# Gate sums of an adaLN layer: from GpSimd's elementwise adds to 32-column products on TensorE

## The chip, the cores and the metric

One Trainium2 chip, all 8 cores. Each core computes one block of 128 tokens of the output, and redoes the part of the earlier tokens that its block needs, so all cores run the same program on different data and do not talk to each other. The metric is the device time of the slowest core in microseconds: 402.31 us, the median of 3 runs (401.95 to 402.67).

## The reference, cut to what matters

A decoder layer with sliding-window attention and an mLSTM branch. A conditioning vector c makes three rows of 1024 numbers, shift, scale and gate; the first two change the input of the layer, the third weighs its output:

```python
mod = jax.nn.silu(c) @ w_ada[l] + b_ada[l]
shift, scale, gate = jnp.split(mod, 3, axis=-1)
h = rmsnorm(x, norm_w[l]) * (1.0 + scale[:, None, :]) + shift[:, None, :]
proj = h @ w_in[l]
...
merged = jax.nn.sigmoid(ga) * y_att + jax.nn.sigmoid(gm) * y_m
x = x + gate[:, None, :] * (merged @ w_out[l])
return rmsnorm(x, final_norm_w)
```

The change touches only `gate`: for each of the 1024 output channels, the sum over 1024 rows of silu(c) times w_ada, plus b_ada. It is the same for all tokens and is used in the last step alone.

## The kernel before, in words

The program is written engine by engine (SyncE, called SP here, starts most DMAs; TensorE, ScalarE, GpSimd and VectorE compute), each engine's instructions stand in the order of the source, and semaphores are waited for by hand. Weights come in chunks of 1024 x 512 numbers, four DMAs of 512 KB each, into a ring of eight 8 KB slots: chunks take the lower four slots and the upper four in turn. ScalarE makes the rounded high part of a chunk (`split_high`, line 363), VectorE the rest (`split_low`, line 369), and TensorE multiplies in three passes (`passes`, lines 453 to 455).

The gate's part of w_ada is the chunk `adag`: four DMAs of 1 MB (line 387) into the lower four slots. Each tile holds 128 partitions x 8 row groups x 256 channels. GpSimd's `gate_sums(q)` (lines 1161 to 1173) multiplies tile q by silu(c), halves it three times by adds, and adds the 256 results of each partition to `gate_acc`, whose row 0 was loaded with b_ada. Late in the program TensorE sums `gate_acc` over its partitions with a product against a matrix of ones (line 778), and VectorE copies the result (line 1687).

The next chunk in the lower slots is `kv`, the weights of attention's keys and values. Its four loads (line 389) wait on SP until `gate_sums(q)` has freed slot q. SP's queue is in order: behind them stand the loads of `aq0` (which wait until `key_tile(7)` has used chunk `k1`), those of `aq1` (until the products of `kv` have run), and then the reloads of x (line 398), which wait for the product `kvp`.

Around that place TensorE's order is: `key_tile(4)`, `key_query(0)` (line 544), `key_tile(5)`, `key_query(1)`, `key_tile(6)`, the first half of `key_tile(7)`, `key_query(2)`, its second half, then `kvo` and `kvp` with chunk `kv`, `key_query(3)`, `aq0`, `aq1`. VectorE's order is: the angles of the rotary embedding (lines 1420 to 1434), `decay_scores(0)` (line 1399), `sum_scores(0)` (line 1407), `convolve_key(4)` (lines 1296 to 1303), and so on. GpSimd's four `mask_own(h)` (line 1159), each of which ScalarE's decays of head h wait for, stand between the gate sums.

Of the kernel before, what the change touches and what calls it, by code (L numbers as in the profile page):

```python
# [25 lines left out]
MH = 4  # L26
# [36 lines left out]

ADA_STEPS = KT + 1

GATE_STEPS = 5
# [34 lines left out]
def token_use(name):  # L101
# [32 lines left out]
    [name for name, banks in BANK_USES if b in banks and name not in TOKEN_CHUNKS and name != "mods"])}  # L134


def build(nc, x, weights, ada, vec_pack, row_pack, selectors, w_gates, positions, sinks, inv_freq, b_gate, final_w, out):
    with ExitStack() as ctx:
# [14 lines left out]
        def own(name, shape, dt=F32):  # L153
            return place(name, shape, dt, region(4 * int(np.prod(shape[1:]))))
# [91 lines left out]
        ones_r = own("ones_r", [P, P], F32R)  # L246
# [54 lines left out]
        def wide(name):  # L301
# [17 lines left out]
        (ones_made, zeros_made, wg_step, c_ready, x_squared, x_root, x_normed, xt_act, xt_dve, acc_made, mod_full, mod_step,  # L319
         h_made, h_hi_made, h_lo_made, ho_made, own_made, acc_zeroed) = (sem(n) for n in (  # L320
             "ones_made", "zeros_made", "wg_step", "c_ready", "x_squared", "x_root", "x_normed", "xt_act", "xt_dve", "acc_made",
# [15 lines left out]
        gate_stepped, gate_ready, ga_made, gm_made, att_hi_made, att_ready, y_att_made = (  # L337
            sem(n) for n in ("gate_stepped", "gate_ready", "ga_made", "gm_made", "att_hi_made", "att_ready", "y_att_made"))
# [36 lines left out]
        def _(sp):  # L375
            def load(name, first=0, last=UNITS):
                for q in range(first, last):
                    s = slot_of(name, q)
                    before = earlier(name)[-1] if earlier(name) else None
                    if name == "mq0":  # L380
                        sp.wait_ge(mod_full, UNITS + q + 1)
                    elif before == "adag":
                        sp.wait_ge(gate_stepped, GATE_STEPS * (q + 1))
                    elif before is not None:
                        sp.wait_ge(slot_free[s], token_use(before) + 1)
                    if name == "adag":
# [62 lines left out]
        def _(pe):  # L449
# [154 lines left out]

            def turn_tiles(name, src, first, banks=1):
                emptied(pe, name)
                for b in range(banks):
                    for j in range(4):
                        n = first + 4 * b + j
                        ins = pe.transpose(bank(BANKS[name][b])[:, j * P:(j + 1) * P], src[:, n * P:(n + 1) * P], ident)  # L610
                    filled(ins, name, b)
# [33 lines left out]
            pe.wait_ge(wg_step, 6)  # L645
# [50 lines left out]
            key_query(0)  # L696
            key_tile(5, 1, "k1")
# [78 lines left out]
            pe.wait_ge(gate_stepped, UNITS * GATE_STEPS)  # L776
            for half in range(2):
                filled(pe.matmul(bank(BANKS["gate"][half]), ones[:, :], gate_acc[:, half * HALF:(half + 1) * HALF], start=True, stop=True), "gate", half)
# [351 lines left out]
        def _(pool):  # L1130
            pool.memset(gate_acc[:, :], 0.0).then_inc(acc_zeroed, 1)
            pool.memset(ones[:, :], 1.0).then_inc(ones_made, 1)
            pool.memset(neg_half[:, :], -0.5).then_inc(ones_made, 1)
            pool.wait_ge(ones_made, 2)
# [26 lines left out]
            def gate_sums(q):  # L1161

                s = slot_of("adag", q)
                tile = ada_tile[s]
                a = gate_acc[:, q * 2 * P:(q + 1) * 2 * P]
                pool.wait_ge(slot_loaded[s], 16 * (slot_use("adag") + 1))
                pool.tensor_tensor(tile[:, :, :], tile[:, :, :], silu_c[:, :, None].broadcast_to([P, KT, 2 * P]), ALU.mult).then_inc(gate_stepped, 1)
                for step in range(GATE_STEPS - 2):
                    n = KT >> (step + 1)
                    pool.wait_ge(gate_stepped, GATE_STEPS * q + step + 1)  # L1170
                    pool.tensor_tensor(tile[:, 0:n, :], tile[:, 0:n, :], tile[:, n:2 * n, :], ALU.add).then_inc(gate_stepped, 1)
                pool.wait_ge(gate_stepped, GATE_STEPS * (q + 1) - 1)
                pool.tensor_tensor(a, a, tile[:, 0, :], ALU.add).then_inc(gate_stepped, 1)

            pool.wait_ge(bg_loaded, 16)
            mask_own(0)
            gate_sums(0)
            mask_own(1)
            gate_sums(1)
            gate_sums(2)  # L1180
            mask_own(2)
            gate_sums(3)
            mask_own(3)
# [26 lines left out]
        def _(dve):  # L1210
            dve.wait_ge(ones_made, 1)
            dve.tensor_copy(ones_r[:, :], ones[:, :]).then_inc(wg_step, 1)
# [38 lines left out]
            dve.wait_ge(cols_loaded, 16)  # L1251
            norm_x(0)
# [28 lines left out]
            dve.wait_ge(wg_step, 2)  # L1281
            for part in range(2):
                dve.tensor_copy(w_g[:, :, 32 * part:32 * part + MH], w_gf[:, :, MH * part:MH * (part + 1)]).then_inc(wg_step, 1)
            dve.wait_ge(wg_step, 4)
# [154 lines left out]
            sum_scores(0)  # L1439
            convolve_key(4)  # L1440
# [366 lines left out]
```

## Time and profile before

| | |
|---|---|
| median of 3 runs | 402.31 us |
| the profiled execution's own time | 404.2 us |
| its span on the slowest core (core 4) | 402.3 us |
| spans of the 8 cores | 390.9 to 402.3 us |
| busy: TensorE, VectorE, ScalarE, GpSimd | 351.6, 297.5, 247.9, 55.5 us |
| moved by DMA | 75.69 MB, mean 188 GB/s |

The span is the time from the first to the last instruction of one core; the execution's own time has what lies around it too. A busy share is an average over stages. The start of the program (to about 37 us) loads x and waits for it, the middle is a row of products, and the last 20 us are a chain of small steps. What is bound by what is read for each stage from the windows, the waits and the timelines.

### The profile page before, as it was taken

What the parts mean: (1) busy time and instruction counts of PE and PEld (TensorE: products, weight loads), DVE (VectorE), ACT (ScalarE), POOL (GpSimd) and SP (SyncE); (2) the same over time, 40 slices, a digit from 0 to 9 for tenths busy, and PEclk for the clock granted to TensorE, in tenths of its full rate; (3) what the DMA queues carried; (4) which work ended last, traced back from release to release, by engine and by line L of the source; (5) the groups of instructions that cost most, each with busy time, mean ns of one, the idle gap of its engine ahead of it and who ended that gap; (6) DMA issues with size and microseconds to landing.
All of it is one profiled execution on the core that took longest, in us unless ns stands there. A gap on an engine that the chain in (4) does not pass through costs nothing.

```text
span 402.3 us, 4978 instructions; the slowest of 8 cores (390.9 to 402.3 us)
## 1 busy us (share of the span) xinstructions
PE 351.6 (87%) x1802; PEld 293.1 (73%) x1802; DVE 297.5 (74%) x458; ACT 247.9 (62%) x363; POOL 55.5 (14%) x59
## 2 busy tenths in 40 slices
PE   0595989998599999999788869999999999987882
PEld 0584768777597888878666648888888888975672
DVE  0789998647459998789977796474776655968975
ACT  3583557244455737978547796696897646659531
POOL 1420000300000979920000000000000000010000
PEclk9998999999979999999989989999999999999998
DMA  7999953005809211157999876236438854999701
GB/s 186 328 322 259 334 176 105 0 2 160 253 13 288 125 52 54 53 147 238 277 269 268 246 281 210 78 132 210 144 119 266 297 209 171 295 307 338 258 0 53
DMA packets 27634, 75.69 MB, mean 188 GB/s; under 512 B 2901, under 2 KB 11093, under 8 KB 26074
## 3 DMA queue, kind: packets, MB, share of 16 engines
q1 hardware_dynamic: 27322, 74.85, 58.7%
q10 hardware_dynamic: 288, 0.52, 0.4%
q8 instruction: 14, 0.23, 0.2%
q14 instruction: 10, 0.08, 0.1%
HBM read 74.84 MB, written 0.52 MB: 187 GB/s over the span
## 4 chain that ended last, share of the span: by engine, by line
PE 55%; DVE 14%; issue 11%; DMA 10%; SPq 6%; ACT 2%; POOL 1%; DVEq 0%; POOLq 0%; ACTq 0%
PE pp L453 14%; PE pp L454 14%; PE pp L455 14%; DMA raw<-weights 7%; SPq L398 4%; PE pp L513 4%; DMA x_in<-x 3%; DVE acc L1226 3%; PE pp L544 3%; DVE keys L1303 2%; PE pp L574 2%; DVE w_lo L369 2%; DVE x_lo L1507 1%; SPq L389 1%; DVE ht_lo L1265 1%
## 5 line engine op out<-in xcount | busy, mean ns | idle before, releaser
L369 DVE TENSOR_TENSOR w_lo<-raw,w_hi 128x1024 fp32r<-128x1024 f32 x88 | 103.1, 1221 | 16.2 <-ACT w_hi L363 15.1
L363 ACT ACTIVATE w_hi<-raw 128x1024 fp32r<-128x1024 f32 x88 | 88.7, 1052 | 30.3 <-DMA raw<-weights 29.2
L453 PE MATMUL pp<-ht_hi,w_hi 128*128 128x512 f32 x128 | 52.2, 408 | 6.7 <-DVE ht_lo L1265 6.6
L453 PE MATMUL pp<-w_hi,ho_hi 128*128 128x512 f32 x104 | 43.5, 418 | 10.1 <-DVE w_lo L369 9.9
L454 PE MATMUL pp<-ht_lo,w_hi 128*128 128x512 f32 x128 | 50.5, 395 | 0.0
L455 PE MATMUL pp<-ht_hi,w_lo 128*128 128x512 f32 x128 | 50.4, 394 | 0.0
L454 PE MATMUL pp<-w_lo,ho_hi 128*128 128x512 f32 x104 | 42.5, 408 | 0.0
L455 PE MATMUL pp<-w_hi,ho_lo 128*128 128x512 f32 x104 | 42.2, 405 | 0.0
L453 PEld LDWEIGHTS pp<-ht_hi,w_hi 128*128 128x128 f32 x128 | 24.4, 191 | 13.1 <-issue 8.3
L453 PEld LDWEIGHTS pp<-w_hi,ho_hi 128*128 128x128 f32 x104 | 20.1, 194 | 17.9 <-issue 9.3
L1303 DVE SCALAR_TENSOR_TENSOR keys<-pp,vec,keys 128x1021 f32<-128x1021 f32 (+2 forms) x24 | 30.8, 1282 | 0.9
L455 PEld LDWEIGHTS pp<-ht_hi,w_lo 128*128 128x128 f32 x128 | 24.4, 191 | 5.3
L454 PEld LDWEIGHTS pp<-ht_lo,w_hi 128*128 128x128 f32 x128 | 24.5, 192 | 4.6
L453 PE MATMUL pp<-at_hi,x_hi 128*128 128x512 f32 x64 | 25.4, 397 | 0.2 <-DVE x_lo L1507 0.2
L470 PE MATMUL pp<-vec,x_in 128*128 128x128 f32 x64 | 12.1, 368 | 15.3 <-DVE x_in L1234 15.3
L454 PE MATMUL pp<-at_lo,x_hi 128*128 128x512 f32 x64 | 24.9, 390 | 0.0
L455 PE MATMUL pp<-at_hi,x_lo 128*128 128x512 f32 x64 | 24.9, 390 | 0.0
L455 PEld LDWEIGHTS pp<-w_hi,ho_lo 128*128 128x128 f32 x104 | 20.4, 196 | 5.0
L837 ACT ACTIVATE xt<-xt,shift,scale 128x512 f32<-128x512 f32 x16 | 12.9, 808 | 17.2 <-DVE scale L1247 17.1
L454 PEld LDWEIGHTS pp<-w_lo,ho_hi 128*128 128x128 f32 x104 | 20.4, 196 | 4.3
L513 PE MATMUL pp<-h_own,raw 128*128 128x132 f32 x128 | 18.0, 309 | 5.4 <-ACTq L870 4.2
L470 PEld LDWEIGHTS pp<-vec,x_in 128*128 128x128 f32 x64 | 11.1, 199 | 15.9 <-issue 12.4
(253 smaller groups left out, 713.8 us busy)
## 6 DMA issues: line engine op xcount, KB each, us to landing
raw<-weights SPq DMA_DIRECT2D x96, 512.0 KB, 6.0
ada_tile<-ada SPq DMA_DIRECT2D x12, 1024.0 KB, 11.1
x_in<-x SPq DMA_DIRECT2D x8, 512.0 KB, 13.3
x<-x SPq DMA_DIRECT2D x8, 512.0 KB, 11.9
aside_raw<-weights SPq DMA_DIRECT2D x4, 512.0 KB, 7.2
fin_w<-final_w SPq DMA_DIRECT2D x1, 512.0 KB, 6.1
res<-x SPq DMA_DIRECT2D x1, 512.0 KB, 7.6
vec<-vec_pack ACTq DMA_DIRECT2D x1, 256.0 KB, 4.3
```

The source lines that it names most:

```text
L363: act.activation(w_hi[s][:, :, :], raw[s][:, :, :], ACT.Copy).then_inc(hi_made, 1)
L369: dve.tensor_tensor(w_lo[s][:, :, :], raw[s][:, :, :], w_hi[s][:, :, :].bitcast(F32), ALU.subtract).then_inc(lo_made, 1)
L398: sp.dma_start(x2[:, :, n, :], x_v[:, n, :].rearrange("p (d c) -> p d c", c=P)).then_inc(x_loaded[n], 16)
L453: pe.matmul(o, lh, rh, start=first, stop=False)
L454: pe.matmul(o, lh, rl, start=False, stop=False)
L455: return pe.matmul(o, ll, rh, start=False, stop=last)
L470: ins = pe.transpose(bank(BANKS[f"xt{n}"][half])[:, j * P:(j + 1) * P], x_in[:, n, (4 * half + j) * P:(4 * half + j + 1) * P], ident)
L513: ins = pe.matmul(bank(BANKS[name][tile])[:, 0:LEAD + P], raw[s][:, k % 2, w], h_own[:, k, :], start=(k == 0), stop=(k == KT - 1))
L544: ins = pe.matmul(bank(BANKS[name][n // 4])[:, (n % 4) * P:(n % 4 + 1) * P], keys[:, h % 2, f, n * P:(n + 1) * P], query[:, 2 * h + f, :], ...
L837: act.activation(h, h, ACT.Identity, scale=scale[:, k:k + 1], bias=shift[:, k:k + 1]).then_inc(h_made, 1)
L1226: ins = dve.scalar_tensor_tensor(out=a, in0=ada_tile[s][:, k, :], scalar=silu_c[:, k:k + 1], in1=a, op0=ALU.mult, op1=ALU.add)
L1303: dve.scalar_tensor_tensor(out=k[:, late:], in0=wide(f"key{c}")[:, 0:S - late], scalar=col(V_CK, 4 * c + j), in1=k[:, late:], op0=ALU.mult ...
```

## The change

TensorE makes the gate's sums, right behind `key_query(0)`. VectorE spreads silu(c) once to 32 equal columns for each of the 8 row groups (`c_wide`). For each tile q, eight products multiply a row group's 256 channels with 32 such columns. Product n writes to the output partitions 32 (n mod 4) to 32 (n mod 4) + 31, so that four products in a row go to four column groups of the array, and the next four add to them. The 32 rows of a group are equal. VectorE adds the 128 x 1024 result to `gate_acc` behind `sum_scores(0)`, and the late product takes one row of each group with a matrix `pick` that has ones in rows 0, 32, 64 and 96. The sums use banks 6 and 7, between `m_bc`/`g_col` and `s1`. SP's loads of `kv` wait for the new products instead of GpSimd's adds. GpSimd keeps its four `mask_own` and makes `pick` at the start; a copy of the ones that nothing used is gone.

```diff
-GATE_STEPS = 5
+GROUP = 32
+GROUPS = P // GROUP
...
-              ("mq11", (2, 3)), ("row_m", (6,)), ("key4", (4, 5)), ("g_col", (7,)), ("m_bc", (6,)), ("s0", (2, 3)), ("key5", (0, 1)), ("s1", (6, 7)), ("key6", (4, 5)), ("key7", (2, 3)), ("s2", (6, 7)),
+              ("mq11", (2, 3)), ("row_m", (6,)), ("key4", (4, 5)), ("g_col", (7,)), ("m_bc", (6,)), ("s0", (2, 3)), ("gsum", (6, 7)), ("key5", (0, 1)), ("s1", (6, 7)), ("key6", (4, 5)), ("key7", (2, 3)), ("s2", (6, 7)),
...
                     elif before == "adag":
-                        sp.wait_ge(gate_stepped, GATE_STEPS * (q + 1))
+                        sp.wait_ge(gate_summed, q + 1)
...
+            def gate_sums():
+                emptied(pe, "gsum")
+                pe.wait_ge(c_spread, 1)
+                for q in range(UNITS):
+                    s = slot_of("adag", q)
+                    pe.wait_ge(slot_loaded[s], 16 * (slot_use("adag") + 1))
+                    o = slice((q % 2) * 2 * P, (q % 2 + 1) * 2 * P)
+                    for turn in range(KT // GROUPS):
+                        for g in range(GROUPS):
+                            n = GROUPS * turn + g
+                            ins = pe.matmul(pp[GROUP * g:GROUP * (g + 1), 6 + q // 2, o], c_wide[:, n, :], ada_tile[s][:, n, :],
+                                            start=(turn == 0), stop=(turn == KT // GROUPS - 1))
+                    ins.then_inc(gate_summed, 1)
...
             key_query(0)
+            gate_sums()
             key_tile(5, 1, "k1")
...
-            pe.wait_ge(gate_stepped, UNITS * GATE_STEPS)
+            pe.wait_ge(picked, GROUPS + 1)
+            pe.wait_ge(gate_moved, 1)
             for half in range(2):
-                filled(pe.matmul(bank(BANKS["gate"][half]), ones[:, :], gate_acc[:, half * HALF:(half + 1) * HALF], start=True, stop=True), "gate", half)
+                filled(pe.matmul(bank(BANKS["gate"][half]), pick[:, :], gate_acc[:, half * HALF:(half + 1) * HALF], start=True, stop=True), "gate", half)
...
+            pool.memset(pick[:, :], 0.0).then_inc(picked, 1)
+            pool.wait_ge(picked, 1)
+            for g in range(GROUPS):
+                pool.memset(pick[GROUP * g:GROUP * g + 1, :], 1.0).then_inc(picked, 1)
+            pool.wait_ge(picked, GROUPS + 1)
...
-            pool.wait_ge(bg_loaded, 16)
-            mask_own(0)
-            gate_sums(0)
-            mask_own(1)
-            gate_sums(1)
-            gate_sums(2)
-            mask_own(2)
-            gate_sums(3)
-            mask_own(3)
+            for h in range(MH):
+                mask_own(h)
...
-            dve.wait_ge(ones_made, 1)
-            dve.tensor_copy(ones_r[:, :], ones[:, :]).then_inc(wg_step, 1)
...
             dve.wait_ge(cols_loaded, 16)
+            dve.tensor_copy(c_wide[:, :, :], silu_c[:, :, None].broadcast_to([P, KT, GROUP])).then_inc(c_spread, 1)
...
             sum_scores(0)
+            dve.wait_ge(gate_summed, UNITS)
+            dve.wait_ge(bg_loaded, 16)
+            dve.tensor_tensor(gate_acc[:, :], pp[:, 6:8, :].rearrange("p b c -> p (b c)"), gate_acc[:, :], ALU.add).then_inc(gate_moved, 1)
+            dve.wait_ge(gate_moved, 1)
+            for b in BANKS["gsum"]:
+                dve.nop().then_inc(bank_free[b], 1)
             convolve_key(4)
```

The order of TensorE behind `key_query(0)` (line 544 before, 547 after): `query` and `keys` are its operands, `w_hi`, `w_lo` and `ht` those of `key_tile(5)`. Before:

```order
L544 MATMUL pp<-query,keys 128x128 [waits q_ready,key_ready,bank_free3,bank_free2]
L544 MATMUL pp<-query,keys 128x128 x15
L453 MATMUL pp<-ht_hi,w_hi_133 128x512 [waits lo_made,bank_free1,bank_free0]
L454 MATMUL pp<-ht_lo,w_hi_133 128x512
L455 MATMUL pp<-ht_hi,w_lo_125 128x512
```

And now:

```order
L547 MATMUL pp<-query,keys 128x128 [waits q_ready,key_ready,bank_free3,bank_free2]
L547 MATMUL pp<-query,keys 128x128 x15
L619 MATMUL pp<-ada_tile_140,c_wide 32x256 [waits c_spread,slot_loaded0,bank_free7,bank_free6]
L619 MATMUL pp<-ada_tile_140,c_wide 32x256 x7
L619 MATMUL pp<-ada_tile_141,c_wide 32x256 [waits slot_loaded1]
L619 MATMUL pp<-ada_tile_141,c_wide 32x256 x7
L619 MATMUL pp<-ada_tile_142,c_wide 32x256 [waits slot_loaded2]
L619 MATMUL pp<-ada_tile_142,c_wide 32x256 x7
L619 MATMUL pp<-ada_tile_143,c_wide 32x256 [waits slot_loaded3]
L619 MATMUL pp<-ada_tile_143,c_wide 32x256 x7
L456 MATMUL pp<-ht_hi,w_hi_133 128x512 [waits lo_made,bank_free1,bank_free0]
L457 MATMUL pp<-ht_lo,w_hi_133 128x512
```

The 32 new products stand between `key_query(0)` and `key_tile(5)`; nothing else of TensorE's order has moved. VectorE at the same place (`at_f` is written by `decay_scores`, `nq_sum` by `sum_scores`, `keys` by `convolve_key(4)`), before:

```order
L1399 SCALAR_TENSOR_TENSOR at_f<-pp,dec_174 128x4x128 [waits dec_ready,bank_full2]
L1399 SCALAR_TENSOR_TENSOR at_f<-pp,dec_175 128x4x128 [waits at_made,dec_ready,bank_full3]
L1407 TENSOR_REDUCE nq_sum<-at_f 128x128 [waits at_made]
L1296 TENSOR_TENSOR pp<-pp,vec 128x7x3 [waits key_tapped]
L1303 SCALAR_TENSOR_TENSOR keys<-pp,vec,keys 128x1021 [waits key_masked]
```

And now:

```order
L1402 SCALAR_TENSOR_TENSOR at_f<-pp,dec_174 128x4x128 [waits dec_ready,bank_full2]
L1402 SCALAR_TENSOR_TENSOR at_f<-pp,dec_175 128x4x128 [waits at_made,dec_ready,bank_full3]
L1410 TENSOR_REDUCE nq_sum<-at_f 128x128 [waits at_made]
L1445 TENSOR_TENSOR gate_acc<-pp,gate_acc 128x1024 [waits bg_loaded,gate_summed]
L1299 TENSOR_TENSOR pp<-pp,vec 128x7x3 [waits gate_moved,key_tapped]
L1306 SCALAR_TENSOR_TENSOR keys<-pp,vec,keys 128x1021 [waits key_masked]
```

One add of 1024 channels from the banks stands ahead of `convolve_key(4)`, and waits for the last of TensorE's new products. SP's queue keeps its order; the four loads of `kv` behind `adag` (slots 113 to 116 here) wait for another semaphore, those of `aq0` (117 on) for the same as before:

```order
L392 DMA raw_113<-weights 128x1024 [waits gate_summed]
L392 DMA raw_114<-weights 128x1024 [waits gate_summed]
L392 DMA raw_115<-weights 128x1024 [waits gate_summed]
L392 DMA raw_116<-weights 128x1024 [waits gate_summed]
L392 DMA raw_117<-weights 128x1024 [waits slot_free4]
```

Before, the first four of these waited for `gate_stepped`, which GpSimd counted up.

## Rows read from the trace of the kernel before

**Rows 1.** The page: the span, and the busy time of each engine.

```profile
span 402.3 us, 4978 instructions; the slowest of 8 cores (390.9 to 402.3 us)
PE 351.6 (87%) x1802; PEld 293.1 (73%) x1802; DVE 297.5 (74%) x458; ACT 247.9 (62%) x363; POOL 55.5 (14%) x59
```

**Rows 2.** Windows: length, busy PE PEld DVE ACT POOL, clock, DMA, GB/s.

```profile
134.00:135.00 1.00, 1.00 (x12) 1.00 (x11) 1.00 (x1) 1.00 (x1) 1.00 (x1) 1.00 0.00 0
...
131.00:174.00 43.00, 43.00 (x240) 37.38 (x239) 36.30 (x36) 30.14 (x51) 38.23 (x24) 1.00 0.18 64
174.00:197.00 23.00, 22.86 (x116) 18.98 (x115) 21.19 (x28) 15.67 (x23) 0.00 (x0) 1.00 0.81 242
```

**Rows 3.** SP's waits, in total: who waits for whom, us, times, longest.

```profile
SPq L389 <- POOL gate_acc L1173: 50.4, 4, 19.3
```

**Rows 4.** SP's timeline from 90 us: start, length, instructions.

```profile
140.97 47.88 SPq L389 DMA_DIRECT2D raw<-weights  x12
188.89 6.60 SPq L398 DMA_DIRECT2D x<-x  x3
```

**Rows 5.** TensorE's timeline: key_query(0), key_tile(5), kvp's last, then its waits.

```profile
133.42 3.73 PE L544 MATMUL pp<-query,keys 128*128 128x128 f32 x32
136.91 0.48 PE L453 MATMUL pp<-ht_hi,w_hi 128*128 128x512 f32 x1
...
151.40 0.48 PE L453 MATMUL pp<-ht_hi,w_hi 128*128 128x512 f32 x1
...
188.10 0.39 PE L455 MATMUL pp<-w_hi,ht_lo 128*128 128x512 f32 x1
...
199.99 0.47 PE L453 MATMUL pp<-w_hi,ho_hi 128*128 128x512 f32 x1 [2.32 <-DVE w_lo L369]
...
209.65 1.06 PE L726 MATMUL pp<-vec,q_rot 128*128 128x128 f32 x8 [0.97 <-DVE q_rot L1478]
...
221.11 0.47 PE L453 MATMUL pp<-w_hi,ho_hi 128*128 128x512 f32 x1 [1.15 <-DVE w_lo L369]
...
226.15 0.50 PE L453 MATMUL pp<-w_hi,ho_hi 128*128 128x512 f32 x1 [2.00 <-DVE w_lo L369]
...
238.28 0.47 PE L453 MATMUL pp<-w_hi,ho_hi 128*128 128x512 f32 x1 [3.19 <-DVE w_lo L369]
```

**Rows 6.** Products on half the array's rows: their forms, two calls, one call.

```profile
L553 PE MATMUL pp<-k_t,q_t x32: 376/376/480, 217.0 to 263.9; 64*128 64x256 f32 x32
...
216.99 2.96 PE L553 MATMUL pp<-k_t,q_t 64*128 64x256 f32 x16
...
246.46 1.99 PE L553 MATMUL pp<-k_t,q_t 64*128 64x256 f32 x8
```

**Rows 7.** Windows of those products alone: two calls, then one call.

```profile
218.10:218.50 0.40, 0.40 (x6) 0.40 (x6) 1.00 0.83 287
247.20:247.60 0.40, 0.40 (x3) 0.35 (x2) 1.00 1.09 379
```

**Rows 8.** VectorE's timeline: gate_sum, then the angles to convolve_key(4), and key_query(2).

```profile
87.51 1.22 DVE L1326 TENSOR_TENSOR gate_sum<-pp,gate_low 36x1024 f32<-36x1024 f32 x1 [5.58 <-ACT gate_low L909]
...
132.19 3.27 DVE L1420 CAST pos_f<-pos_i 128x2 f32<-128x2 int32 x1 [0.24 <-DVE keys L1303]
...
145.86 3.92 DVE L1303 SCALAR_TENSOR_TENSOR keys<-pp,vec,keys 128x1021 f32<-128x1021 f32 x3
...
169.82 0.69 DVE L1399 SCALAR_TENSOR_TENSOR at_f<-pp,dec 128x512 f32<-128x512 f32 x1 [1.86 <-PE pp L544]
```

**Rows 9.** Timelines of GpSimd and VectorE at the program's start.

```profile
9.32 0.22 POOL L1138 TENSOR_SCALAR x_ms<-x_ms 128x1 f32<-128x1 f32 x1 [7.46 <-ACT squares L818]
...
10.34 0.75 DVE L1234 TENSOR_SCALAR x_in<-x_in,x_rstd 128x1024 f32<-128x1024 f32 x1 [8.26 <-POOL x_rstd L1140]
```

**Rows 10.** GpSimd's timeline: the first gate sum's multiply.

```profile
131.84 3.60 POOL L1167 TENSOR_TENSOR ada_tile<-ada_tile,silu_c 128x2048 f32<-128x2048 f32 x1
```

More of the change, by code:

```diff
@@ L133 @@
 FULL_USE = {(name, b): n for b in range(8) for n, name in enumerate(
-    [name for name, banks in BANK_USES if b in banks and name not in TOKEN_CHUNKS and name != "mods"])}
+    [name for name, banks in BANK_USES if b in banks and name not in TOKEN_CHUNKS and name not in ("mods", "gsum")])}
 def build(nc, x, weights, ada, vec_pack, row_pack, selectors, w_gates, positions, sinks, inv_freq, b_gate, final_w, out):
@@ L245, in build @@
         ones = own("ones", [P, P])
-        ones_r = own("ones_r", [P, P], F32R)
+        c_wide = own("c_wide", [P, KT, GROUP])
+        pick = own("pick", [P, P])
         w_g_at = region(KT * 100 * 4)
@@ L317, in build @@
         bank_free = [sem(f"bank_free{b}") for b in range(8)]
-        (ones_made, zeros_made, wg_step, c_ready, x_squared, x_root, x_normed, xt_act, xt_dve, acc_made, mod_full, mod_step,
+        (ones_made, picked, c_spread, zeros_made, wg_step, c_ready, x_squared, x_root, x_normed, xt_act, xt_dve, acc_made, mod_full, mod_step,
          h_made, h_hi_made, h_lo_made, ho_made, own_made, acc_zeroed) = (sem(n) for n in (
-             "ones_made", "zeros_made", "wg_step", "c_ready", "x_squared", "x_root", "x_normed", "xt_act", "xt_dve", "acc_made",
+             "ones_made", "picked", "c_spread", "zeros_made", "wg_step", "c_ready", "x_squared", "x_root", "x_normed", "xt_act", "xt_dve", "acc_made",
              "mod_full", "mod_step", "h_made", "h_hi_made", "h_lo_made", "ho_made", "own_made", "acc_zeroed"))
@@ L336, in build @@
             sem(n) for n in ("x2_hi_made", "x2_ready", "nq_summed", "nq_copied", "u_shifted", "u_made", "u_hi_made", "u_ready"))
-        gate_stepped, gate_ready, ga_made, gm_made, att_hi_made, att_ready, y_att_made = (
-            sem(n) for n in ("gate_stepped", "gate_ready", "ga_made", "gm_made", "att_hi_made", "att_ready", "y_att_made"))
+        gate_summed, gate_moved, gate_ready, ga_made, gm_made, att_hi_made, att_ready, y_att_made = (
+            sem(n) for n in ("gate_summed", "gate_moved", "gate_ready", "ga_made", "gm_made", "att_hi_made", "att_ready", "y_att_made"))
         den_step, h_squared, h_rooted, h_scaled, h_made_out, hm_hi_made, hm_ready = (
@@ L644, in _ @@
             emptied(pe, "gates")
-            pe.wait_ge(wg_step, 6)
+            pe.wait_ge(wg_step, 5)
             for half in range(2):
@@ L1159, in mask_own @@
                 pool.tensor_tensor(dec[1][:, 3, :], m_bc[:, h, :], causal, ALU.add).then_inc(own_masked, 1)
[L1161 to L1173, printed above, removed]
-            pool.wait_ge(bg_loaded, 16)
-            mask_own(0)
-            gate_sums(0)
-            mask_own(1)
-            gate_sums(1)
-            gate_sums(2)
-            mask_own(2)
-            gate_sums(3)
-            mask_own(3)
+            for h in range(MH):
+                mask_own(h)
             def scale_az(i):
@@ L1280, in _ @@
             dve.wait_ge(small_loaded, 16 * 4)
-            dve.wait_ge(wg_step, 2)
+            dve.wait_ge(wg_step, 1)
             for part in range(2):
                 dve.tensor_copy(w_g[:, :, 32 * part:32 * part + MH], w_gf[:, :, MH * part:MH * (part + 1)]).then_inc(wg_step, 1)
-            dve.wait_ge(wg_step, 4)
+            dve.wait_ge(wg_step, 3)
             for part in range(2):
```

## The prediction

> **What bounds the kernel now.** I read the page first: TensorE is busy for 351.6 of 402.3 us [rows 1]. That is only an average, so the stage of the change comes next, from the windows. GpSimd makes the gate's sums between 131 and 174 us. In that stretch TensorE is busy for 43.00 of 43.00 us at a granted clock of 1.00 (2.4 GHz), and from 174 to 197 us for 22.86 of 23.00 [rows 2]. So the stage is bound by TensorE's own instruction stream, and it waits there for nobody beyond 0.14 us. GpSimd is busy for 38.23 of the 43 us in the same stretch [rows 2].
>
> Then the queue of loads. SP waits 50.4 us in four waits for GpSimd's sums [rows 3], which is the largest number that the change takes away. But SP's queue starts no load between `kv` and the reload of x that matters earlier than TensorE asks for it: the twelve loads of `kv`, `aq0` and `aq1` go out between 140.97 and 188.85 us, and the first x reload goes out at 188.89 us [rows 4], 0.4 us after TensorE's last `kvp` product (it starts at 188.10 us, [rows 5]). So behind this place the loads are paced by TensorE, not by GpSimd. TensorE's waits from there on are 2.32, 0.97, 1.15, 2.00 and 3.19 us, all for VectorE [rows 5]; VectorE in turn waited for TensorE's `key_query(2)` (1.86 us at 169.82 us, [rows 8]).
>
> **What the change removes.** GpSimd's 20 instructions, most of those 38.23 us, on an engine that nobody waits for except SP. SP's wait for the `kv` loads goes, and they start some 20 to 30 us sooner. What is late next is TensorE itself: it reaches `kvo` when `key_tile(7)` is done, whenever the weights are there. The most that it can win is the 0.14 us of idle time [rows 2]. I count 0.14.
>
> VectorE also gains. Its cast of 128 x 2 numbers at 132.19 us takes 3.27 us and ends with GpSimd's multiply (131.84 + 3.60 = 135.44; [rows 8, 10]), and the angles behind it are slow in the same way: 13.7 us pass from this cast to `convolve_key(4)` at 145.86 [rows 8]. Without GpSimd's work most of the angles' time goes. But TensorE waited for none of it (43.00 of 43.00), so I count 0 for that.
>
> **What it adds beside other work.** GpSimd's memsets for `pick` and VectorE's copy to `c_wide` stand at the start, where GpSimd idles 7.46 us up to 9.32 us and VectorE 8.26 us up to 10.34 us [rows 9]; short instructions there are hidden. VectorE's add of 128 x 1024 from the banks costs about 1.22 us, as `gate_sum` does with the same number of channels per partition [rows 8]. With it VectorE waits for TensorE's last new product, and `convolve_key(4)` is queued behind it. `key_tile(6)` needs the banks that this frees, and starts at 151.40 us today [rows 5]. VectorE had finished that convolution 1.6 us before (145.86 + 3.92), arrives earlier now, and TensorE gets there later by all that the new products take. So this is hidden; without cover it would be 1.2 us. The four tiles are in memory by then: the DMA share is 0.00 from 134 to 135 us [rows 2], and `key_query(0)` ends at 136.9 us [rows 5].
>
> **What it adds on the path: the price of 32 products.** They stand in a stream that has no gap, so their whole length is on the path. The trace of before has no product on 32 columns of the array, so the price needs bounds. The nearest rows are `scores` (line 553): 256 columns too, but on 64 rows. There one call of 4 products is 8 records, so 32 products are 64 records. One call alone takes 1.99 us with 0.376 us for a record [rows 6]: (1.99 - 0.376) / 7 = 0.23 us from record to record, and 64 x 0.23 = 14.7 us if the products run one after another. That is the upper end.
>
> Two calls in a row, on the array's upper and lower rows, take 2.96 us and not 1.99 + 8 x 0.23 = 3.83 [rows 6]; in the middle 6 records are under way in 0.40 us where one call alone has 3 [rows 7]. So products on different parts of the array do run beside each other, there two at a time at twice the pace. Two at a time would make 7.4 us here; four column groups at a time 14.7 / 4 = 3.7 us, the lower end. I take the lower end: the source puts the four groups in turn, and the row nearest to it shows that two parts gave all of a factor of two, with no loss. To this comes the last record's own length beyond the pace, 0.376 - 0.23 = 0.15 us, since the next full product needs the whole array: 3.85 us.
>
> A rule speaks against this. The Trainium skill (TensorE: Matmul & The Clock Gate, Part 3: Packing small matmuls — row/col tiling) says that matmuls start and end in strict order. Each product here is two records on the same group in a row, so in strict order only the second of one group and the first of the next could overlap. The trace disagrees for rows: strict order would save one step of 0.23 us on two calls, and 3.83 - 2.96 = 0.87 us is saved [rows 6]. It is a rival below. The same section measured 2.38x for three column tiles; an estimate by that share is about 3.2x for four, 4.6 us and not 3.7.
>
> **The sum.** +3.85 - 0.14 = +3.7 us, on TensorE's path from 136.9 us on. Behind it everything is started by TensorE's progress (the x reload by `kvp`, the weight loads by freed slots), so I let all of it move by 3.7 us. For the profiled execution that is 404.2 + 3.7 = 407.9 us of its own time, span 402.3 + 3.7 = 406.0. The median of the runs, 402.31, is 1.9 us below that execution's own time, so the prediction is 402.31 + 3.7 = 406.0 us.
>
> **The rivals.**
>
> A. Two at a time. If records start in order, 64 records make 33 steps: 33 x 0.23 + 0.15 = 7.7 us, 409.9 us. For it: the rule above, and that the lookahead needed for four groups is not shown by any row. Against it: [rows 6, 7].
>
> B. One after another, if column groups do not overlap at all for these products: 14.7 us, 416.9 us. For it: no row shows column groups. Against it: the row groups do overlap.
>
> C. No change: the added time is absorbed, since TensorE's later waits make 2.32 + 0.97 + 1.15 + 2.00 + 3.19 = 9.63 us [rows 5], more than 3.85. That needs their enders (VectorE's splits, DMA) not to move with TensorE. The 1.86 us for which VectorE waits on `key_query(2)` [rows 8], and the x reload right behind `kvp` [rows 4, 5], say that they do. 402.3 us.
>
> D. Faster: the earlier `kv` loads empty the DMA queues (share 0.81 from 174 to 197 us, [rows 2]), so that what lands behind them lands sooner, and TensorE's waits of 1.15, 2.00 and 3.19 us (6.3 us) go. 402.3 + 3.7 - 6.3 = 399.7 us. It decides if those waits end with bytes that were queued before `kvp`'s end; against it the loads of `aq1` and x are themselves only issued as TensorE frees their places.
>
> **How the numbers follow.** Forecast 0.60 (404.5 to 407.5, the pace of four groups uncertain by a fifth and the waits behind it by a microsecond), A 0.17, B 0.12, C 0.06, D 0.05. The range of 402.0 to 411 us holds the forecast, A and C, 0.83, and leaves out B and D. A measurement of this kernel can tell 0.2% (0.8 us) from no change. Slower by more than that: 0.88 (the forecast nearly whole, A, B); within it 0.07; faster 0.05.
>
> **What would show it.** In the changed kernel's trace the new products (line 619) fill a stretch of 3.9 us behind `key_query(0)`, with four or more records under way at once; 7.7 us or 14.7 us show A or B. `key_tile(5)` starts 3.9 us after `key_query(0)` ends, and TensorE is still without a gap up to 197 us. The `kv` loads go out within about 4 us of each other, the x reload right behind `kvp`, 3.7 us later than before measured from `key_query(0)`. VectorE's cast takes well under 1 us. The forecast is wrong if TensorE's waits after 197 us shrink by more than 1 us in total, or if TensorE waits for VectorE's add ahead of `key_tile(6)`.

## The result, and the profile after

The changed kernel is slower by about one per cent. Set side by side on one chip, its times are 405.71, 408.21 and 408.36 us against 401.38 to 402.67 us: a ratio of 1.0109 with a 95% interval of 1.0063 to 1.0154. Run again on another chip the ratio was 1.0084 (1.0029 to 1.0139). The prediction was 406.0 us. (Some executions of either kernel, in which the cores of one die show a lower granted clock, are left out of every comparison here; where a mean span of cores is given, it is over the cores of undisturbed dies.)

The profiled execution took 405.71 us. The page of the changed kernel, beside [rows 1]:

```profile
span 403.6 us, 5099 instructions; the slowest of 8 cores (394.9 to 403.6 us)
PE 356.3 (88%) x1866; PEld 295.5 (73%) x1866; DVE 290.0 (72%) x459; ACT 248.3 (62%) x363; POOL 19.5 (5%) x44
```

A record is one entry of the trace; each of the 32 new products has two. TensorE has 64 records more, GpSimd 36 us less to do. Two profiled executions stand 1.3 us apart in span, but that is one slowest core against another; the stage of the change is where the price is read. The same windows as [rows 2], on the slowest core of the changed kernel (core 3):

```profile
131.00:174.00 43.00, 43.00 (x283) 36.14 (x282) 26.05 (x35) 26.62 (x47) 1.39 (x3) 1.00 0.24 71
174.00:197.00 23.00, 22.86 (x122) 19.25 (x121) 20.78 (x28) 16.61 (x23) 0.47 (x1) 1.00 0.58 175
```

TensorE is as full as before (43.00 of 43.00 us, then 22.86 of 23.00), now with the new records in it. VectorE's busy time in the first window falls from 36.30 to 26.05 us, GpSimd's from 38.23 to 1.39. None of that shortens a stretch in which TensorE has no gap.

TensorE's timeline around the new products, the answer to the first half of [rows 5]:

```profile
133.24 3.73 PE L547 MATMUL pp<-query,keys 128*128 128x128 f32 x32
136.90 3.66 PE L619 MATMUL pp<-ada_tile,c_wide 128*32 128x256 f32 x64
140.49 0.50 PE L456 MATMUL pp<-ht_hi,w_hi 128*128 128x512 f32 x1
...
151.50 3.73 PE L547 MATMUL pp<-query,keys 128*128 128x128 f32 x32
154.99 0.48 PE L456 MATMUL pp<-ht_hi,w_hi 128*128 128x512 f32 x1
```

From the start of `key_query(0)` to that of `key_tile(5)` it was 136.91 - 133.42 = 3.49 us and is now 140.49 - 133.24 = 7.25. To the start of `key_query(1)` it was 14.49 us on all eight cores and is 18.26 on all eight. The new products cost 3.77 us, everywhere. How many of them are under way at once, from the windows of line 619 alone:

```profile
137.50:137.90 0.40, 0.40 (x16) 0.24 (x8) 1.00 0.00 0
138.50:138.90 0.40, 0.40 (x16) 0.23 (x12) 1.00 0.00 0
```

In 0.40 us one call on half the rows had 3 records under way and two calls had 6 [rows 7]; here it is 16.

SP's waits and its timeline, beside [rows 3, 4]:

```profile
SPq L392 <- PE pp L619: 18.5, 4, 16.9
```

```profile
138.03 54.41 SPq L392 DMA_DIRECT2D raw<-weights  x12
192.48 6.37 SPq L401 DMA_DIRECT2D x<-x  x3
```

The wait for the gate's sums shrinks from 50.4 to 18.5 us. The first of the twelve loads goes out at 138.03 us, while the new products still run, and the reload of x at 192.48. From `key_query(0)` that is 59.24 us where it was 188.89 - 133.42 = 55.47: later by 3.77 us, the price and nothing else.

VectorE's timeline, beside [rows 8]: the cast, the new add, and the convolution behind it.

```profile
131.99 0.17 DVE L1423 CAST pos_f<-pos_i 128x2 f32<-128x2 int32 x1 [0.24 <-DVE keys L1306]
...
140.63 1.23 DVE L1445 TENSOR_TENSOR gate_acc<-pp,gate_acc 128x1024 f32<-128x1024 f32 x1 [0.35 <-PE pp L619]
142.10 0.19 DVE L1299 TENSOR_TENSOR pp<-pp,vec 128x21 f32<-128x21 f32 x1 [0.25 <-DVE gate_acc L1445]
142.32 3.92 DVE L1306 SCALAR_TENSOR_TENSOR keys<-pp,vec,keys 128x1021 f32<-128x1021 f32 x3
```

The cast falls from 3.27 to 0.17 us, the add takes 1.23 with a wait of 0.35, and `convolve_key(4)` ends at 146.24, 8.75 us ahead of `key_tile(6)` at 154.99.

What TensorE waits for behind this, the second half of [rows 5]:

```profile
203.04 0.47 PE L456 MATMUL pp<-w_hi,ho_hi 128*128 128x512 f32 x1 [1.79 <-DVE w_lo L372]
...
212.69 1.06 PE L745 MATMUL pp<-vec,q_rot 128*128 128x128 f32 x8 [0.97 <-DVE q_rot L1487]
...
223.79 0.47 PE L456 MATMUL pp<-w_hi,ho_hi 128*128 128x512 f32 x1 [0.43 <-DVE w_lo L372]
...
227.33 0.50 PE L456 MATMUL pp<-w_hi,ho_hi 128*128 128x512 f32 x1 [0.51 <-DVE w_lo L372]
...
239.55 0.77 PE L456 MATMUL pp<-w_hi,ho_hi 128*128 128x512 f32 x1 [3.18 <-DVE w_lo L372]
```

The first, ahead of `aq1`, was 2.32 us on the core shown and 2.14 to 2.84 on all of them; it is 1.79 here and on the others alike. This is the one wait that shrinks on every core, by 0.35 us at least. The next ones differ from core to core within one kernel.

### The profile page after: what moved, and what is told of

It reads as the page before. It is cut to its first block, busy times and chain, and to the rows that moved or that the text cites. A ratio compares the mean times of both kernels' runs of the same rounds, so it can differ in the third digit from the quotient of the medians.

```text
span 403.6 us, 5099 instructions; the slowest of 8 cores (394.9 to 403.6 us)
## 1 busy us (share of the span) xinstructions
PE 356.3 (88%) x1866; PEld 295.5 (73%) x1866; DVE 290.0 (72%) x459; ACT 248.3 (62%) x363; POOL 19.5 (5%) x44
## 4 chain that ended last, share of the span: by engine, by line
PE 55%; DVE 13%; DMA 11%; issue 11%; SPq 6%; ACT 2%; POOL 1%; DVEq 0%; POOLq 0%; ACTq 0%
PE pp L456 14%; PE pp L458 13%; PE pp L457 13%; DMA raw<-weights 8%; SPq L401 4%; PE pp L516 3%; DVE acc L1228 3%; DMA x_in<-x 3%; PE pp L547 3%; DVE keys L1306 2%; PE pp L577 2%; DVE w_lo L372 2%; SPq L392 2%; DVE x_lo L1516 1%; DVE ht_lo L1268 1%
## 5 line engine op out<-in xcount | busy, mean ns | idle before, releaser
L372 DVE TENSOR_TENSOR w_lo<-raw,w_hi 128x1024 fp32r<-128x1024 f32 x88 | 103.1, 1219 | 14.8 <-ACT w_hi L366 13.7
```

The source lines that it names most:

```text
L372: dve.tensor_tensor(w_lo[s][:, :, :], raw[s][:, :, :], w_hi[s][:, :, :].bitcast(F32), ALU.subtract).then_inc(lo_made, 1)
```

## The experiments

The theory: the price is what 64 records take on four column groups at a time, all of it stands on TensorE's path, and taking the sums from GpSimd gives next to nothing back. Against it stood that fewer groups run beside each other, that records start in order, that the early loads pay something back, and that GpSimd's slowing of VectorE had cost time.

### The changed kernel again

> The changed kernel once more, unaltered, beside the kernel before on the same chip, as the mark for the three that run with it. Theory (the products' length lies on TensorE's path, and 0.4 us comes back in the wait ahead of aq1): from key_query(0) to key_query(1) 18.26 us against 14.49 before on every core, and a time of about 3.4 us over before, ratio near 1.008. Rival (something else in the program was made slower too): the same 3.77 us in that stretch, but a ratio of 1.012 or more.

Ratio 1.0084 (1.0029 to 1.0139); `key_query(0)` to `key_query(1)` 18.27 us; mean span of cores 397.9 against 394.7 us in the kernel before. The second chip gives the same price and a time nearer to the sum.

### The change without its products

```diff
-                    for turn in range(KT // GROUPS):
-                        for g in range(GROUPS):
-                            ins = pe.matmul(...)
-                    ins.then_inc(gate_summed, 1)
+                    pe.nop().then_inc(gate_summed, 1)
```

> The changed kernel without its 32 products on TensorE (the gate's sums are left out, so the gate is wrong; VectorE's add takes gate_acc twice instead of the banks). Everything else of the change is in: GpSimd is rid of its sums, the kv loads start early. Theory: this is the ceiling of what the removal alone can win, and it is next to nothing, because TensorE waited for neither GpSimd nor the kv loads: 14.49 us from key_query(0) to key_query(1), and 0 to 0.5 us less than before, ratio 0.9985 to 1.000. Rival D of the prediction (the early kv loads make later transfers land sooner): 2 us or more less than before, ratio 0.995 or less, and waits of TensorE from 195 to 245 us that are shorter by 2 us or more.

This kernel leaves out the gate's sums. One execution of it counts, of 399.69 us (the kernel before beside it: 400.22 to 401.51), so there is no ratio; the mean span of cores is 394.3 against 394.7 us. `key_query(0)` to `key_query(1)` is 14.49 us again. TensorE's timeline on core 6 has `key_tile(5)` 3.49 us behind `key_query(0)`, and the wait ahead of `aq1`:

```profile
130.25 3.73 PE L547 MATMUL pp<-query,keys 128*128 128x128 f32 x32
133.74 0.48 PE L456 MATMUL pp<-ht_hi,w_hi 128*128 128x512 f32 x1
...
196.27 0.47 PE L456 MATMUL pp<-w_hi,ho_hi 128*128 128x512 f32 x1 [1.80 <-DVE w_lo L372]
```

So what GpSimd's 36 us of work, SP's wait for it and VectorE's slow stretch are worth, once gone, shows in the trace in the wait ahead of `aq1` alone, 1.80 us here. These few executions cannot resolve half a microsecond in the mean span; but the 6.3 us that the early `kv` loads might have paid back would show, and do not.

### One group, two groups, and two other orders on four

Four runs put the same 64 records elsewhere in the array or in another order, and VectorE's add takes the rows that each of them writes; the loops, shortened:

```diff
 one group:   -  for turn in range(KT // GROUPS): for g in range(GROUPS): ... pp[GROUP * g:GROUP * (g + 1), ...]
              +  for n in range(KT): ... pp[0:GROUP, ...]
 two groups:  +  for turn in range(KT // 2): for g in range(2): n = 2 * turn + g
 pairs:       +  for g in range(GROUPS): for turn in range(KT // GROUPS):
 tile/group:  +  for n in range(KT): ... pp[GROUP * q:GROUP * (q + 1), ...]
```

One group:

> All 32 products write to the same 32 output partitions, so they use one column group and accumulate over all 8 row groups of a tile; the result is that of the changed kernel. Theory (column groups run beside each other, one group runs its records one after another at 0.216 us): 64 records in 13.8 us, 10.3 us more than four groups, and all of it in the time: about 13.8 us over before, ratio 1.034. Rival (what was gained is not the overlap but the short 32-column weights, so the pace stays near 0.052 us): the same time as the changed kernel, ratio 1.008 to 1.011. Second rival (later waits absorb what is added): 13.8 us in the stretch, but less than 10 us in the time.

Two groups in turn:

> The products use two column groups in turn instead of four, and accumulate over four row groups each; the result is that of the changed kernel. Theory (each group goes at 0.216 us a record, groups beside each other): 64 records in 6.9 us, key_query(0) to key_query(1) in 14.49 + 7.2 = 21.7 us. Rival (records start in strict order, two of a group in a row): 33 steps of 0.216 us, 7.1 us, nearly the same; this run gives the pace by groups, 13.6, then 6.9, then 3.3 us, and the next two decide on the order.

Four groups, but with both products of a group, four records, in a row:

> The changed kernel with the order of the products turned round within a tile: both products of a column group stand in a row (four records), then the next group. Theory (a record whose group is busy does not hold up those behind it, over at least four records): near the changed kernel, 3.3 to 4.5 us for the 64 records. Rival (strict order of starts): three of each four records wait for the one ahead, so 16 runs of three steps and more: 48 steps of 0.216 us, 10.4 us. Between them (a lookahead of few records): 5 to 8 us.

Four groups, but a whole tile, 16 records, on one group before the next:

> All eight products of a tile (16 records in a row) go to one column group, each tile to another; VectorE then adds the four pieces. Theory (lookahead over a few records only, as in the rows of scores where the second call began when three records of the first were left): the tiles overlap only where one ends and the next begins, about 64 - 3 x 3 = 55 steps of 0.216 us, 11.9 us. Rival (as deep as the queue: all four tiles run beside each other): 3.3 to 4.5 us. Strict order: 61 steps, 13.2 us.

The rows of the new products in the four timelines, in that order:

```profile
137.66 14.00 PE L617 MATMUL pp<-ada_tile,c_wide 128*32 128x256 f32 x64
```

```profile
135.71 7.10 PE L619 MATMUL pp<-ada_tile,c_wide 128*32 128x256 f32 x64
```

```profile
135.58 3.73 PE L619 MATMUL pp<-ada_tile,c_wide 128*32 128x256 f32 x64
```

```profile
135.87 11.50 PE L617 MATMUL pp<-ada_tile,c_wide 128*32 128x256 f32 x64
```

One group runs 64 records in 13.62 us from the first start to the last, 13.62 / 63 = 0.216 us from one to the next. In that unit:

| arrangement | `key_query(0)` to `(1)`, us | above 14.49 | less 0.30, in steps of 0.216 | if groups overlap freely |
|---|---|---|---|---|
| one group | 28.60 | 14.11 | 64 | 64 |
| two groups in turn | 21.70 | 7.21 | 32 | 32 |
| four in turn (the change) | 18.26 | 3.77 | 16 | 16 |
| four, four records each in a row | 18.34 | 3.85 | 16 | 16 |
| four, sixteen each in a row | 26.11 | 11.62 | 52 | 16 |

One constant of 0.30 us (going into the narrow products and out of them, with the 0.16 us by which the last record is longer than a step) and one pace explain all five. The price is on the path to its full size: with one group the ratio is 1.0341 (1.0311 to 1.0371), which is 13.7 us of 402. The other three runs count one execution each, of 406.12, 402.76 and 412.55 us, beside 399.23 to 401.68 us of the kernel before. In the fourth row, if records started in order, only the last record of a group and the first of the next could overlap, and the 64 records would take 49 steps, 10.6 us; they take 16 steps. A window of that run, in the first step of the new products (which start at 135.58 us), has one record of each group under way already:

```profile
135.60:135.70 0.10, 0.10 (x4) 0.10 (x8) 1.00 0.00 0
```

So the fourth group's first record ran ahead of nine that stand before it in the program, three of each group before it. In the fifth row, 12 of 64 steps are saved, four at each of the three changes of group: there the next group's first record starts when three of the group before have yet to start. One limit fits both: a record that waits for its group does not hold up those behind it, as long as no more than about three of the same group wait. That is a reading of these two runs; lengths between four and sixteen were not run.

### GpSimd busy as before

GpSimd gets 20 multiplies of the old sizes on an array that nobody reads, among its `mask_own`, in the changed kernel.

```diff
+                    n = (KT, KT // 2, KT // 4, KT // 8, 1)[step]
+                    pool.tensor_tensor(junk[:, 0:n, :], junk[:, 0:n, :], b, ALU.mult).then_inc(junk_step, 1)
```

> The changed kernel, with GpSimd doing as many multiplies of the same sizes between its mask_own calls as the gate's sums took before, on a scratch tile that nobody reads; kv's loads still wait for TensorE's products alone. Theory (GpSimd's work slows VectorE, but nobody on the path): VectorE's cast of 128 x 2 takes 2 to 4 us again instead of 0.17, the stretch from key_query(0) to key_query(1) stays at 18.26 us, and the time is that of the changed kernel, ratio 1.005 to 1.012. Rival (the removal of GpSimd's work gave something back to the path): 0.4 us or more over the changed kernel, with the wait ahead of aq1 back at 2.14 us instead of 1.79.

Ratio 1.0088 (1.005 to 1.0125), as without it. GpSimd's row and VectorE's, from their timelines:

```profile
131.19 3.60 POOL L1194 TENSOR_TENSOR junk<-junk,silu_c 128x2048 f32<-128x2048 f32 x1
```

```profile
131.59 3.22 DVE L1439 CAST pos_f<-pos_i 128x2 f32<-128x2 int32 x1 [0.24 <-DVE keys L1322]
```

The cast is slow again and ends with the multiply (131.59 + 3.22 = 134.81, 131.19 + 3.60 = 134.79). `key_query(0)` to `(1)` stays at 18.26 us, and the wait ahead of `aq1` at 1.8 on all cores: GpSimd's hold on VectorE costs TensorE's path up to there nothing, and its end is not what gave the 0.35 us.

### The same products where TensorE waits

TensorE waits 4.25 us ahead of the first half of `mq1`. This kernel makes the 32 products there, on constants, since the gate's rows are not in memory yet; the gate's own sums are left out, so its time says what a gap hides and no more.

```diff
+            for q in range(UNITS):
+                for turn in range(KT // GROUPS):
+                    for g in range(GROUPS):
+                        n = GROUPS * turn + g
+                        pe.matmul(pp[GROUP * g:GROUP * (g + 1), 7, 0:2 * P], c_wide[:, n, :], vec[:, V_IDENT:V_IDENT + 2 * P], ...)
             query_tiles("mq1", (0,))
```

> As the kernel without products, but 32 products of the same shape on other data (256 columns of constants, results unused) stand where TensorE waits some 4 us for the first weights of mq1, ahead of query_tiles(mq1). The gate's sums are left out as there. Theory (a product costs what it pushes, not what it lasts): the wait of 3.6 to 4.8 us ahead of mq1 swallows nearly all of the 3.4 us, and the time is that of the kernel without products within 0.5 us. Rival (TensorE's added work costs its length wherever it stands, for instance by the clock or by the mode of the array): about 3.4 us over the kernel without products.

Ratio 0.9997 (0.9939 to 1.0055), an interval of some 2 us each way; mean span of cores 393.1 us against 394.7 in the kernel before and 394.3 in the one without products: the 3.4 us of the rival are not there. What nobody had looked for is in the products that follow. TensorE's timeline in the kernel before, and a window of it (the granted clock is the third number from the end):

```profile
110.27 6.71 PE L513 MATMUL pp<-h_own,raw 128*128 128x132 f32 x32 [4.25 <-ACTq L870]
...
117.05 3.87 PE L513 MATMUL pp<-h_own,raw 128*128 128x132 f32 x32
```

```profile
112.00:115.00 3.00, 3.00 (x15) 3.00 (x15) 2.36 (x2) 2.97 (x4) 0.00 (x0) 0.50 0.00 0
```

and the same of this one:

```profile
107.79 3.66 PE L691 MATMUL pp<-vec,c_wide 128*32 128x256 f32 x64
111.38 3.87 PE L516 MATMUL pp<-h_own,raw 128*128 128x132 f32 x32
```

```profile
112.00:115.00 3.00, 3.00 (x29) 3.00 (x28) 1.23 (x1) 2.07 (x3) 0.00 (x0) 1.00 0.03 11
```

Behind the wait the granted clock was 0.50 (1.2 GHz), and 32 records took 6.71 us; with the gap filled it stays at 1.00 (2.4 GHz) and they take 3.87. So 2.84 us more went behind the wait of 4.25 us, and this run does not part the products that the wait hides from the clock that they hold up. The next runs take the clock alone.

### Filling the waits, with GpSimd's sums kept

That suggested a version of the kernel before: its own waits filled with products of the identity whose results nobody reads.

```diff
+            emptied(pe, "row_t")
+            for _ in range(16):
+                pe.matmul(bank(7)[:, 0:P], ident, ident, start=True, stop=True)
             query_tiles("mq1", (0,))
...
+            for _ in range(8): ...
             own_chunk("aq1")
...
+            for _ in range(12): ...
             own_chunk("mo0")
```

The first fill alone, all three, and the first in the changed kernel:

> The kernel before, GpSimd's sums kept, with 16 identity products (about 0.22 us each, 3.4 us, results unused) in TensorE's wait of some 4.2 us ahead of mq1. Theory W: what paid for the new products in e6_in_wait was the granted clock, which falls to 1.2 GHz behind this wait in the kernel before; so any work there does it. The 32 records of mq1 behind it take 3.9 us and not 6.7 at clock 1.00, key_query(0) to key_query(1) stays 14.5 us, and the time falls by about 2.8 us: ratio 0.993. Rival: the gain in e6 came from the sums leaving GpSimd or the loads running earlier; then the ratio is 1.000.

> As e8_warm_mq1, with 8 more such products in the wait ahead of aq1 (2.3 us) and 12 in the wait ahead of mo0 (3.2 us), behind each of which the granted clock falls as well in the kernel before (0.72 over 200 to 206 us, 0.66 over 238 to 243 us). Theory W: each stretch gives back its share, 0.28 x 6 = 1.7 us and 0.34 x 5 = 1.7 us, so 2.8 + 3.4 = 6.2 us in all, ratio 0.985. Rival: these two waits end with VectorE's splits and loads that TensorE's progress paces, so a faster TensorE only waits longer at the next chunk: ratio 0.993, as e8_warm_mq1.

> The changed kernel with the 16 identity products ahead of mq1. Theory W: the 3.8 us of the gate's products stay on the path and 2.8 us come back at mq1: ratio to the kernel before 1.009 - 0.007 = 1.002, key_query(0) to key_query(1) 18.3 us. Rival: the warmer start of the query changes nothing behind the products: 1.009.

No ratio came of these three: one execution of the first counts (397.86 us), one of the second (397.18), one of the kernel before beside them (399.62), and three of the third (402.84 to 407.85). The traces show more. Of the first fill, on core 6:

```profile
105.29 3.84 PE L675 MATMUL pp<-vec 128*128 128x128 f32 x32
109.15 3.84 PE L513 MATMUL pp<-h_own,raw 128*128 128x132 f32 x32
```

`mq1` takes 3.84 us and not 6.71, and `key_query(0)` starts at 129.1 to 130.1 us where the kernel before has 130.9 to 133.7. But the mean span of cores falls by 0.7 us alone (394.0 against 394.7), so most of the 2.8 does not reach the end. In the changed kernel with this fill, `key_query(0)` to `(1)` is 18.26 us as ever, and the mean span is 2.7 us above the kernel before, where the theory had some 0.8. Without the fill it was 3.2 us above on one chip and, with GpSimd busy, 1.9 on another (397.5 against 395.6), so what this fill gives back to the changed kernel cannot be read across chips. Here the theory that clock regained is time regained missed.

All three fills once more:

> The kernel of e9_warm_three once more, since that comparison had one undisturbed execution of it alone (397.18 us, and 399.62 us of the kernel before beside it). There the wait ahead of mq1 was filled on all cores, key_query(0) started 2 to 4 us earlier, and cores 4 to 7 ended at 391 to 393 us where the kernel before has 396 to 402. Theory W: ratio 0.98 to 0.99. Rival: the slowest core sets the time and pays the waits back, as its last weights land when they land; then 0.993 to 1.000.

397.07 us against 400.75, a ratio of 0.9909 (0.989 to 0.9928): it is faster than the kernel before. The clock behind the two later waits, in the kernel before (behind `aq1` at 199.99 us, behind `mo0` at 238.28) and here (core 1):

```profile
200.00:206.00 6.00, 6.00 (x19) 4.80 (x20) 5.21 (x7) 1.97 (x2) 0.00 (x0) 0.72 1.02 268
238.00:243.00 5.00, 4.72 (x14) 3.79 (x15) 4.60 (x7) 4.17 (x12) 0.61 (x1) 0.66 0.45 152
```

```profile
197.00:203.00 6.00, 6.00 (x28) 4.78 (x28) 5.56 (x8) 2.13 (x2) 0.00 (x0) 1.00 0.99 278
231.00:236.00 5.00, 4.50 (x23) 3.62 (x22) 4.71 (x7) 4.93 (x12) 0.10 (x1) 1.00 0.63 229
```

The clock is 1.00 in both. The gain, 0.9% or some 3.6 us, lies between theory and rival, below the 6.2 us worked out from the clock. Part is paid back in new waits. One shows on core 1, ahead of `key_query(3)`, where the kernel before waits on no core: ScalarE's last key comes behind a split that waited for its load.

```profile
182.82 1.07 ACT L363 ACTIVATE w_hi<-raw 128x1024 fp32r<-128x1024 f32 x1 [2.55 <-DMA raw<-weights]
...
186.24 3.81 PE L544 MATMUL pp<-query,keys 128*128 128x128 f32 x32 [1.08 <-ACT keys L864]
```

What takes the rest, these runs do not tell. The three fills together with the change were not run.

## Why the prediction was right, and which of its steps was not

**What bounds the stage: held.** TensorE's stream has no gap in either kernel (43.00 of 43.00), and a price put into it moved `key_query(1)` by just itself, on all cores, in five arrangements from 3.77 to 14.11 us.

**The price of 32 products: held, with two small errors that nearly cancel.** 3.85 us were predicted, 3.77 measured. The pace from one record to the next was taken as 0.23 us, worked out from a busy time that held a longer first step; it is 0.216. 64 records on four groups make 16 x 0.216 = 3.46 us, not 3.7. On the other side the sum had 0.15 us for the end of the last record and nothing for the turn from full products to narrow ones; both together are 0.30. The choice of the lower bound was what mattered, and the row it leaned on, two calls on the two halves of the array's rows [rows 6, 7], carried over to column groups without loss. One premise was not so: the kernel before does have a product on 32 columns (line 665, two records of 128 columns), but two records on one group show nothing of groups beside each other, so the bounds stood as they were.

**The rule that records start and end in order: it did not hold.** The change itself takes 16 steps where that rule makes 33, and four records in a row on each group take 16 and not 49. The Trainium skill (TensorE: Matmul & The Clock Gate, Part 3: Packing small matmuls — row/col tiling) says that matmuls keep strict order. These runs disagree: 49 steps would be 10.6 us, and 3.35 were measured from the first start to the last. By the estimate of 3.2x that the prediction drew from the figure for three column tiles in that section of the Trainium skill, the price would have been 4.6 us; one group against four measured 13.62 / 3.28 = 4.2.

**What the removal gives back: the step that missed.** The prediction counted 0.14 us, the gap ahead of `kvo`, because the weights would be there. That gap is still there (22.86 of 23.00 us). What came back instead are 0.35 us ahead of `aq1` on every core, and more on three of them, about which the prediction said nothing. They come down through VectorE's queue, in two places. The first is the pause ahead of the first rotation of the keys; VectorE's timeline before, and after:

```profile
185.36 0.42 DVE L1472 TENSOR_TENSOR rot_c<-pp,cos 128x256 f32<-128x256 f32 x1 [0.67 <-DVE keys L1303]
```

```profile
188.41 0.42 DVE L1481 TENSOR_TENSOR rot_c<-pp,cos 128x256 f32<-128x256 f32 x1 [0.32 <-DVE keys L1306]
```

0.67 us became 0.32, on all eight cores, and `aq1`'s splits stand behind it. It is there without the products and with GpSimd busy again (0.35), so neither the price nor GpSimd's work makes it. The second place is VectorE's four splits of `kv`. In the kernel before, on core 0, and then on core 2, where the last of them waits:

```profile
173.32 4.63 DVE L369 TENSOR_TENSOR w_lo<-raw,w_hi 128x1024 fp32r<-128x1024 f32 x4
...
182.66 0.42 DVE L1472 TENSOR_TENSOR rot_c<-pp,cos 128x256 f32<-128x256 f32 x1 [0.67 <-DVE keys L1303]
```

```profile
175.44 3.49 DVE L369 TENSOR_TENSOR w_lo<-raw,w_hi 128x1024 fp32r<-128x1024 f32 x3
179.55 1.23 DVE L369 TENSOR_TENSOR w_lo<-raw,w_hi 128x1024 fp32r<-128x1024 f32 x1 [0.61 <-ACT w_hi L363]
...
185.49 0.42 DVE L1472 TENSOR_TENSOR rot_c<-pp,cos 128x256 f32<-128x256 f32 x1 [0.67 <-DVE keys L1303]
```

On core 2 ScalarE's split had waited 2.65 us for the last `kv` load, and the four splits take 5.34 us and not 4.63; the wait ahead of `aq1` is 2.84 us there and 2.14 on core 0, which is the same 0.7. On core 4 it is 4.82 and 2.32. In the changed kernel all cores have 4.63 and 1.79. So the last weights came late for VectorE's splits on three of eight cores, the slowest among them, and there the early loads did give something back. The pause of 0.67 us is the same on cores with early and with late loads, and also in the kernel with three fills, which keeps VectorE's old program. That speaks for the changed order of VectorE's instructions as its cause and against the loads; what in that order makes it, no run tells, and the cause stays open.

**The sum.** 3.77 - 0.35 = 3.42 us is 0.85% of 402.3, beside the measured 1.0084 and within the interval of 1.0109. With its own terms the prediction had 3.7 us. The first comparison's 408.2 us is above the point forecast; the slowest of eight cores, which differ by 9 us in span within one execution, scatters enough for that, though no run shows it to be the reason. That the sum comes so near the second ratio is in part luck: its interval is 2 us wide each way, and in mean spans of cores the change costs 3.2 us on one chip, and 1.9 on another both with GpSimd busy and with four records each in a row (397.5 against 395.6). How much of the price later waits take up is not known to a microsecond.

**Hidden work: held.** The memsets, the copy at the start and VectorE's add show nowhere in TensorE's waits; the add has 8.75 us of cover. That VectorE's cast would be quick was right, and worth nothing, which the run with GpSimd busy shows. The Trainium skill (SBUF — State Buffer, Who interferes with whom) says that casts can enter a mode that takes the port pair which VectorE shares with GpSimd, and that whoever comes second is then blocked for the other's whole instruction. The trace agrees: the cast's end and the multiply's are 0.02 us apart.

**A test that was badly set.** The prediction called itself wrong if TensorE's waits after 197 us shrank by more than 1 us in total. On the slowest core of each execution they did, from TensorE's waits in total:

```profile
PE pp L453 <- DVE w_lo L369: 8.7, 4, 3.2
```

```profile
PE pp L456 <- DVE w_lo L372: 5.9, 4, 3.2
```

With the smaller waits it is 9.9 against 7.4 us. But the slowest core is also the one that waits most in either execution, and it is another core after. Over all eight cores the sums are 5.5 to 9.9 us before and 4.9 to 7.4 after: the medians, 6.75 and 6.1, shrink by 0.65 us, the means, 7.2 and 6.2, by 1.0, of which 0.35 to 1.05 on each core is the wait ahead of `aq1`. So over the cores the test comes out at its limit, with one execution of either kernel; it had to be set over all cores.

**The rivals.** Two at a time and one after another fell with the 16 records in 0.40 us, and the runs on two groups and on one show what they would have cost: 7.2 and 14.1 us, beside 7.7 and 14.7 as forecast. Absorption of the whole price fell with the fixed distance to the reload of x and the ratios. The gain by early loads fell with the change without its products.

## What to carry to other kernels

Work moved to an engine whose stage has no gap costs its whole length there, however idle the engine that it leaves: price it by the path, and look for a stage in which the new engine waits. There, in the same kernel, 32 products of the same shape (on constants) cost nothing measurable. Products on narrow parts of the array belong on different groups in turn, or in runs of four records per group; sixteen in a row lose three quarters of the steps that overlap saves (12 of 48 are left).

## What the runs showed of the hardware that was not expected

- A wait of 4.25 us of TensorE is followed by windows at a granted clock of 0.50 (112 to 115 us), in which 32 records take 6.71 us and not 3.87; shorter waits of 2.32 and 3.19 us are followed by windows at 0.72 and 0.66. Products that nobody reads, in the gap, hold it at 1.00.
- The clock so regained is only partly time: 2.8 us at one place made 0.7 us in the mean span of cores (394.0 against 394.7), three places together 2.6 us (392.6 against 395.2).
- Records on four column groups run at four times the pace of one group, with 0.30 us for going in and out. A record of a free group starts ahead of nine earlier ones that wait, if three of each group do; with sixteen of one group in a row it starts only when three of them are left.
